# Reordering the last quarter of an HGRN2 scan beside the output projection that follows it

## The chip, the cores and the metric

The kernel runs on one core of a Trainium2 chip. The metric is the device time of one execution in microseconds (us), the median of three runs. A core has a matrix engine (TensorE, "PE"), VectorE ("DVE"), ScalarE ("ACT"), GpSimd ("POOL") and SyncE ("SP"), which here issues the DMAs. Each engine works through its own list of instructions in order, and engines wait for each other on semaphores.

## The reference

A two-layer encoder trunk on 512 tokens of width 1024, in float32. Each layer is a half-step SwiGLU FFN, a token mixer and another half-step FFN, each with an RMSNorm before and after it. The mixer of layer 0 is latent attention, that of layer 1 a bidirectional HGRN2 (a gated linear recurrence). The change touches the HGRN2 mixer:

```
q, z_fw, z_bw, i, g = split(h @ w_in, 5)            # each 512 x 1024
log_f = logaddexp(log(lb), log1p(-lb) + log_sigmoid(z));  k = -expm1(log_f);  q = silu(q)
o = gated_chunk_scan(q, k, i, log_f)                # per direction, S_t = diag(f_t) S_(t-1) + k_t v_t^T, o_t = S_t^T q_t
o = o_forward + flip(o_backward)                    # 8 heads of 128
o = rmsnorm(o, out_norm) * silu(g)                  # per head
return o.reshape(B, S, 1024) @ w_o
```

## The kernel before, in words

**Layout.** Activations stand as 8 chunks of 128 features by 512 tokens. A float32 product is made of three single-pass products: each weight tile (128 x 1024, 512 KB) is loaded by SP into `raw`, ACT rounds it to `w_hi` (`hi_part`, L1035), and DVE or POOL subtract to get `w_lo` (`split`, L1404 on DVE, L466 on POOL). `mm3` (L514 to L516) multiplies hi by hi, hi by lo and lo by hi. One weight tile against 8 chunks is 24 matmuls, a `project()`.

**The HGRN2 sub-layer** has 48 weight tiles: 40 of the input projection (tiles 0 to 39, ten for each of four quarters of two heads) and 8 of the output projection (tiles 40 to 47). The recurrence is computed as scores: a block's scores are built level by level, for masks of width 1, 2, 4, 8, 16 (`masked(n, m)`, 128 small matmuls, L787) and then in blocks of 64, 128, 256 and 512 (`within_64`, `within_128`, `within_256`, `across`, L800 to L836). After each masked level DVE takes the scores out of psum (`keep`, L1615, COPY_PREDICATED into `nearest`) and multiplies the gates of the next level into queries, keys and gates (`update(n, m)`, L1595, L1597, L1600). `values` (L851 to L854) gives the output of a head, `o_statistics` (L873) its sum of squares, ACT the root (`take_root`, L1047), DVE the reciprocal (`reciprocals`, L1371), PE spreads it over the partitions (`widen_o`, L605), and DVE applies it (`normed_output`, L1630). ACT then rounds the head (`o_hi`, L1239) and DVE makes its low part (`o_low`, L1635), which signals `chunk_ready`.

**The last quarter.** While quarter 3 goes through its levels, heads 0 to 5 are already complete up to that rounding, and PE fills the gaps between levels with the output projection: `output_step(h)` waits for `o_low(h)` (`chunk_ready`) and multiplies chunk h into the tiles 40 to 43, which have four psum banks open. In the kernel before, `output_step(0)` and `(1)` work on three tiles (9 matmuls), step 2 brings in tile 43 and catches up (18 matmuls), and steps 3 to 7 have 12. A fifth tile (44) is held in a bank of its own (`fifth_step(h)`, 3 matmuls each): two of its steps stand ahead of `across(3, 0)`, one behind it, the others between the last statistics. Tiles 45 to 47 are whole projects at the end.

**What sets the order.** Nothing is scheduled by the machine or by a planner: each engine's order is the order of the calls in its block of the code, and a wait holds up everything behind it on that engine. Weight tiles stand in a ring of four slots. Two tiles of each sub-layer, and the tiles in `LATE`, have slots elsewhere. A tile's DMA is issued when the tile before it in its slot has been used (`w_free`).

## Time and profile before

| | |
|---|---|
| median of 3 runs | 2186.23 us (2184.65 to 2186.97) |
| profiled execution | 2186.97 us, its span 2185.2 us |
| granted TensorE clock, mean | 0.978 |
| PE busy | 2086.0 us, 95% |
| DVE, ACT, POOL busy | 897.7, 679.5, 664.1 us |
| HGRN2 stage up to its last output matmul | about 1420 to 1791.75 us of the span |

A timeline row gives the start (us from the span's start), the duration, engine, line and operation, what is written and read with the shapes, how many instructions were merged (x), and in brackets how long the engine had been idle before it and what released it. Matmuls overlap, so that the distance from one start to the next counts, not the duration. PE, busy 95%, is read for its gaps and for its clock. Float32 matmuls of the scores count double in the trace (x128 there is x64 in the listing of the program).

### The profile page before, as it was taken

Reading aid. Unit: us, or ns where it says so; the run is one execution under the profiler, and the core shown is the slowest. Engines: PE = TensorE matmul, PEld = TensorE weight load, DVE = VectorE, ACT = ScalarE, POOL = GpSimd, SP = SyncE. Lnnn points to the kernel's source line nnn. Section 1 sums busy time; section 2 is a strip of 40 time slices with the busy share of each in tenths; the row PEclk is TensorE's granted clock in tenths of the full one; section 3 lists DMA queues with packets and bytes.
Section 4 is the critical chain, followed back from the end, with each engine's and each line's share of the span. In section 5 each row is a group of like instructions: output and inputs, shape, how many; then the busy total and the mean of one; then the engine's idle time right before and its main releaser. Section 6 shows DMA issues by size and latency. Waiting matters only on the chain.

```text
span 2185.2 us, 30679 instructions
## 1 busy us (share of the span) xinstructions
PE 2086.0 (95%) x12456; PEld 1685.3 (77%) x12456; DVE 897.7 (41%) x1208; ACT 679.5 (31%) x905; POOL 664.1 (30%) x286
## 2 busy tenths in 40 slices
PE   6999999788899999999999999999999989999997
PEld 5888888654478888887888888778888777888885
DVE  4433421674436333213533311455646746333212
ACT  4222222413333222223222222354544333222221
POOL 2444444120032444442344444200000012444441
PEclk9999999799999999999999999999999999999998
DMA  4222233110022222332222233222212112222332
GB/s 145 87 96 96 94 96 99 68 48 1 1 96 68 96 96 96 92 96 91 86 94 93 94 98 96 75 88 68 66 54 69 60 68 68 95 93 95 94 99 72
DMA packets 51641, 179.57 MB, mean 82 GB/s; under 512 B 5729, under 2 KB 5985, under 8 KB 51553
## 3 DMA queue, kind: packets, MB, share of 16 engines
q1 hardware_dynamic: 51552, 178.30, 25.0%
q8 instruction: 66, 1.08, 0.2%
q14 instruction: 23, 0.18, 0.0%
HBM read 176.18 MB, written 2.10 MB: 82 GB/s over the span
## 4 chain that ended last, share of the span: by engine, by line
PE 89%; DVE 7%; ACT 3%; issue 1%; DMA 1%; SPq 0%; DVEq 0%; ACTq 0%
PE psum L514 27%; PE psum L516 27%; PE psum L515 27%; PE psum L732 1%; PE psum L787 1%; DVE att L1543 1%; PE psum L605 1%; DVE prob L1555 1%; PE psum L725 1%; PE psum L836 1%; DVE xt L1389 0%; DVE t_a L1384 0%; DMA const<-consts 0%; PE psum L851 0%; PE psum L854 0%
## 5 line engine op out<-in xcount | busy, mean ns | idle before, releaser
L466 POOL TENSOR_TENSOR w_lo<-raw,w_hi 128x1024 fp32r<-128x1024 f32 (+1 forms) x282 | 663.9, 2355 | 1489.2 <-ACT w_hi L1035 1489.1
L514 PE MATMUL psum<-xg_hi,w_hi 128*128 128x512 f32 x1896 | 757.6, 400 | 40.2 <-DMA const<-consts 15.9
L516 PE MATMUL psum<-xg_hi,w_lo 128*128 128x512 f32 x1896 | 748.3, 395 | 0.0
L515 PE MATMUL psum<-xg_lo,w_hi 128*128 128x512 f32 x1896 | 746.6, 394 | 0.0
L1035 ACT ACTIVATE w_hi<-raw 128x1024 fp32r<-128x1024 f32 (+1 forms) x339 | 350.8, 1037 | 895.9 <-DMA raw<-w_up 463.9
L514 PEld LDWEIGHTS psum<-xg_hi,w_hi 128*128 128x128 f32 x1896 | 360.1, 190 | 121.3 <-DVE xg_lo L1395 17.6
L516 PEld LDWEIGHTS psum<-xg_hi,w_lo 128*128 128x128 f32 x1896 | 359.6, 190 | 80.7
L515 PEld LDWEIGHTS psum<-xg_lo,w_hi 128*128 128x128 f32 x1896 | 360.4, 190 | 77.4 <-issue 0.2
L514 PE MATMUL psum<-hid_hi,w_hi 128*128 128x512 f32 x704 | 273.9, 389 | 0.0
L516 PE MATMUL psum<-hid_hi,w_lo 128*128 128x512 f32 x704 | 273.9, 389 | 0.0
L515 PE MATMUL psum<-hid_lo,w_hi 128*128 128x512 f32 x704 | 273.9, 389 | 0.0
L1443 DVE TENSOR_TENSOR t_b<-psum,r_pre 128x512 f32<-128x512 f32 x100 | 69.1, 691 | 353.5 <-PE psum L516 352.8
L1462 DVE COPY y<-psum 128x512 f32<-128x512 f32 x48 | 33.2, 692 | 410.1 <-PE psum L516 409.8
L516 PEld LDWEIGHTS psum<-hid_hi,w_lo 128*128 128x128 f32 x704 | 132.2, 188 | 27.6
L515 PEld LDWEIGHTS psum<-hid_lo,w_hi 128*128 128x128 f32 x704 | 132.2, 188 | 27.4
L514 PEld LDWEIGHTS psum<-hid_hi,w_hi 128*128 128x128 f32 x704 | 132.2, 188 | 27.3
L1443 DVE TENSOR_TENSOR t_a<-psum,r_pre 128x512 f32<-128x512 f32 x100 | 69.1, 691 | 152.3 <-PE psum L516 132.2
L1450 DVE TENSOR_TENSOR t_d<-t_c,t_b 128x512 f32<-128x512 f32 x88 | 117.2, 1332 | 16.0 <-ACT t_c L1079 6.2
L1079 ACT ACTIVATE t_c<-t_a 128x512 f32<-128x512 f32 x88 | 55.7, 633 | 145.3 <-DVE t_a L1443 145.3
L1404 DVE TENSOR_TENSOR w_lo<-raw,w_hi 128x1024 fp32r<-128x1024 f32 x57 | 69.7, 1223 | 11.2 <-ACT w_hi L1035 9.9
L1454 DVE TENSOR_TENSOR hid_lo<-t_d,hid_hi 128x512 f32 (+1 forms) x88 | 69.3, 787 | 10.7 <-DVE hid_hi L1452 2.4
L1470 DVE TENSOR_TENSOR sqsum<-sqsum,sq 128x512 f32<-128x512 f32 x36 | 43.3, 1204 | 25.2 <-ACT sq L1042 25.2
(170 smaller groups left out, 1306.3 us busy)
## 6 DMA issues: line engine op xcount, KB each, us to landing
raw<-w_up SPq DMA_DIRECT2D x176, 512.0 KB, 3.2
raw<-w_down SPq DMA_DIRECT2D x64, 512.0 KB, 3.5
raw<-w_hgrn SPq DMA_DIRECT2D x48, 512.0 KB, 3.3
raw<-w_down SPq DMA_DIRECT2D x32, 384.0 KB, 3.1
raw<-w_mla SPq DMA_DIRECT2D x19, 512.0 KB, 3.3
xt<-x_t SPq DMA_DIRECT2D x8, 256.0 KB, 6.6
out<-xt SPq DMA_DIRECT2D x8, 256.0 KB, 2.0
sq<-positions SPq DMA_DIRECT2D x1, 256.0 KB, 9.5
```

What stands on the lines that cost most here:

```text
L466: pool.tensor_tensor(w_lo[slot][:, 0:n], raw[slot][:, 0:n], w_hi[slot][:, 0:n].bitcast(F32), ALU.subtract).then_inc(w_ready, 1)
L514: first = pe.matmul(ps, w_hi[slot][:, at:at + n], hi, start=start, stop=False)
L515: pe.matmul(ps, w_hi[slot][:, at:at + n], lo, start=False, stop=False)
L516: return first, pe.matmul(ps, w_lo[slot][:, at:at + n], hi, start=False, stop=stop)
L1035: act.activation(w_hi[slot][:, 0:n], raw[slot][:, 0:n], ACT.Copy).then_inc(hi_made, 1)
L1079: act.activation(t_c[:, :], t_a[:, :], ACT.Silu).then_inc(silu_done, 1)
L1404: dve.tensor_tensor(w_lo[slot][:, :], raw[slot][:, :], w_hi[slot][:, :].bitcast(F32), ALU.subtract).then_inc(lo_made, 1)
L1443: dve.tensor_tensor(dst, bank(), r_pre[:, :], ALU.mult).then_inc(drained, 1)
L1450: dve.tensor_tensor(t_d[:, :], t_c[:, :], t_b[:, :], ALU.mult).then_inc(dve_step, 1)
L1454: dve.tensor_tensor(hid_lo[:, f, :], t_d[:, :], hid_hi[:, f, :].bitcast(F32), ALU.subtract).then_inc(hidden_ready, 1)
L1462: dve.tensor_copy(y[:, j, :], bank()).then_inc(drained, 1)
L1470: dve.tensor_tensor(sqsum[:, :], sqsum[:, :], src, ALU.add).then_inc(sq_added, 1)
```

## The change

The diff reorders calls of the HGRN2 sub-layer on PE, ACT, DVE and POOL; the number of matmuls stays the same.

- **PE.** The statistics' spread `widen_o(2, 0)` moves ahead of `output_step(0)`. All output steps have 12 matmuls, on four tiles from step 0 on. `widen_o(2, 1)` moves ahead of `output_step(1)`. The fifth tile begins only after `widen_o(3, 0)`: `fifth_step(0..2)` there, `(3, 4)` behind `output_step(6)`, `(5, 6)` behind `widen_o(3, 1)`, and it now has unit bank 7, while the last statistics have bank 6.
- **DVE.** In the last quarter `keep(3, 2)`, `update(3, 2)` and the reciprocals come first, then the eviction of tile 39, the splits of tiles 42 and 43, and `o_low(0)`. `o_low(1)`, `(2)`, `(3)` stand behind `update(3, 4)`, `(3, 8)`, `(3, 16)` instead of ahead of the `keep` of that level. The split of tile 46 leaves DVE.
- **POOL** makes the split of tile 46 too, which is no longer in `LATE` and so takes the slot of tile 40.
- **ACT** takes the root for heads 4 and 5 before the gate of head 7, the first `o_hi` come after that gate; `hi_part` of tile 46 moves behind `o_hi(7)`, ahead of `square_y(0)`; at the stage's begin the rounding of tile 8 comes after two gates instead of four.

```diff
@@ -110,7 +110,7 @@
 FFN_TILES = UP_TILES + DOWN_TILES
 HGRN_TILES = QUARTERS * QUARTER_TILES + KB
 HGRN_OUT = QUARTERS * QUARTER_TILES
-LATE = (HGRN_OUT + RING, HGRN_OUT + RING + 1, HGRN_OUT + RING + 2)
+LATE = (HGRN_OUT + RING, HGRN_OUT + RING + 1)
 TILES_OF = {"ffn": FFN_TILES, "mla": MLA_TILES, "hgrn": HGRN_TILES}
 SUBLAYERS = [("ffn", 0, 0, 1), ("mla", 0, 2, 3), ("ffn", 1, 4, 5),
              ("ffn", 2, 6, 7), ("hgrn", 0, 8, 9), ("ffn", 3, 10, 11)]
@@ -285,8 +285,8 @@
         STAT, WIDE, SCORE, WIDE_KV = 2, 3, 4, 7
         ENTRY_BANKS = (0, 1, 4, 5, 6, 7)
         LONG_RING = (0, 1, 4, 5)
-        MASKED_BANK, FIFTH_BANK, UNIT_BANKS = 6, 6, (7, 2)
-        TAIL_BANKS = 3, UNIT_BANKS[UNITS % 2]
+        MASKED_BANK, UNIT_BANKS, TAIL_BANKS = 6, (7, 2), (3, 6)
+        FIFTH_BANK = UNIT_BANKS[UNITS % 2]
 
         cols_in = sem("cols_in")
         const_in = sem("const_in")
@@ -490,8 +490,9 @@
                 else:
                     for _ in range(PAIR):
                         split()
-                    skip(HGRN_TILES - ENTRY - EXTRA - PAIR - 1)
-                    split()
+                    skip(HGRN_TILES - ENTRY - EXTRA - 2 * PAIR)
+                    for _ in range(PAIR):
+                        split()
 
         @block.tensor
         def _(pe):
@@ -880,21 +881,18 @@
                         pe.wait_ge(chunk_new, normed + PAIR * n + h)
                     widen(h * TB, bank)
 
-                def output_step(h, tiles, banks, begins=(0, 0, 0, 2)):
+                def output_step(h, tiles, banks, last_head=HEADS - 1):
 
                     pe.wait_ge(chunk_ready, chunk.next())
                     for g in range(RING):
-                        if begins[g] > h:
-                            continue
-                        if begins[g] == h:
+                        if h == 0:
                             tiles.append(open_tile(by_dve=True))
                             banks.append(open_group(LONG_RING))
-                        for c in range(h + 1) if begins[g] == h else (h,):
-                            first, last = mm3(banks[g], (tiles[g], c * P, P), xg_hi[:, c, :], xg_lo[:, c, :],
-                                              c == 0, c == HEADS - 1)
-                            if c == g == 0:
-                                tile_before_is_free(first)
-                        if h == HEADS - 1:
+                        first, last = mm3(banks[g], (tiles[g], h * P, P), xg_hi[:, h, :], xg_lo[:, h, :],
+                                          h == 0, h == last_head)
+                        if h == g == 0:
+                            tile_before_is_free(first)
+                        if h == last_head:
                             if g:
                                 first.then_inc(w_free, 1)
                             last.then_inc(group_done, 1)
@@ -936,11 +934,12 @@
                     project()
                     o_statistics(n, range(PAIR), tail)
                     masked(n + 1, 2, closing=n + 2 == QUARTERS)
+                    if n + 2 < QUARTERS:
+                        project()
+                    pe.wait_ge(recip_made, recips.next())
+                    widen_o(n, 0, tail)
                     if n + 2 == QUARTERS:
                         break
-                    project()
-                    pe.wait_ge(recip_made, recips.next())
-                    widen_o(n, 0, tail)
                     masked(n + 1, 4)
                     project()
                     widen_o(n, 1, tail)
@@ -949,11 +948,9 @@
                 n = QUARTERS - 1
                 tiles, banks = [], []
                 output_step(0, tiles, banks)
-                pe.wait_ge(recip_made, recips.next())
-                widen_o(n - 1, 0, tail)
                 masked(n, 4)
+                widen_o(n - 1, 1, tail)
                 output_step(1, tiles, banks)
-                widen_o(n - 1, 1, tail)
                 masked(n, 8)
                 output_step(2, tiles, banks)
                 masked(n, 16)
@@ -963,41 +960,38 @@
                 within_128(n)
                 output_step(5, tiles, banks)
                 within_256(n)
-                fifth = open_scores()
-                fifth_slot = open_tile(by_dve=True)
-                bank_free.more += 1
-
-                def fifth_step(h):
-
-                    first, last = mm3(fifth, (fifth_slot, h * P, P), xg_hi[:, h, :], xg_lo[:, h, :],
-                                      h == 0, h == HEADS - 1)
-                    if h == HEADS - 1:
-                        first.then_inc(w_free, 1)
-                        last.then_inc(group_done, 1)
-
-                fifth_step(0)
-                fifth_step(1)
                 across(n, 0)
-                fifth_step(2)
                 values(n, 0)
                 across(n, 1)
                 o_statistics(n, (0,), TAIL_BANKS[0])
                 values(n, 1)
                 pe.wait_ge(recip_made, recips.next())
                 widen_o(n, 0, TAIL_BANKS[0])
-                fifth_step(3)
-                fifth_step(4)
+                fifth = psum[:, FIFTH_BANK, :]
+                fifth_slot = open_tile(by_dve=True)
+                bank_free.more += 1
+
+                def fifth_step(heads):
+
+                    for h in heads:
+                        first, last = mm3(fifth, (fifth_slot, h * P, P), xg_hi[:, h, :], xg_lo[:, h, :],
+                                          h == 0, h == HEADS - 1)
+                    if h == HEADS - 1:
+                        first.then_inc(w_free, 1)
+                        last.then_inc(group_done, 1)
+
+                fifth_step(range(3))
                 o_statistics(n, (1,), TAIL_BANKS[1])
                 output_step(6, tiles, banks)
+                fifth_step(range(3, 5))
                 pe.wait_ge(recip_made, recips.next())
                 widen_o(n, 1, TAIL_BANKS[1])
-                fifth_step(5)
-                fifth_step(6)
+                fifth_step(range(5, 7))
                 output_step(7, tiles, banks)
-                fifth_step(7)
+                fifth_step(range(7, 8))
                 project()
-                project()
-                project(by_dve=False)
+                for _ in range(PAIR):
+                    project(by_dve=False)
 
             pe.wait_ge(const_in, 16)
             for s, (kind, _, _, _) in enumerate(SUBLAYERS):
@@ -1241,12 +1235,12 @@
                 hi_part()
                 gate(0, 0)
                 gate(0, 1)
+                hi_part()
                 gate(0, 2)
                 gate(0, 3)
                 hi_part()
                 query(0)
                 query(1)
-                hi_part()
                 out_of_psum.more += PAIR
                 values_out(0, 0)
                 hi_part()
@@ -1287,20 +1281,16 @@
                 n = QUARTERS - 1
                 hi_part()
                 output_gate(n, 0)
-                hi_part()
-                act.wait_ge(drained, out_of_psum.count + 1)
-                o_hi(0)
                 take_root([(0, CELLS, P)], TAIL_BANKS[0])
+                hi_part()
                 output_gate(n, 1)
-                o_hi(1)
-                o_hi(2)
-                o_hi(3)
+                hi_part()
+                for head in range(4):
+                    o_hi(head)
                 hi_part()
                 o_hi(4)
                 o_hi(5)
                 nearest_out(n)
-                hi_part()
-                hi_part()
                 hi_part()
                 within_64_out()
                 within_128_out()
@@ -1314,14 +1304,15 @@
                 take_root([(TB, TB, P)], TAIL_BANKS[1])
                 o_hi(HEADS - 1)
                 wide.more += HEADS
+                hi_part()
                 square_y(0)
+                hi_part()
                 square_y(1)
-                hi_part()
                 square_y(2)
+                hi_part()
                 square_y(3)
                 hi_part()
                 square_y(4)
-                hi_part()
                 square_y(5)
                 hi_part()
                 square_y(6)
@@ -1695,16 +1686,11 @@
                     evict()
                     split(s, t + 15)
                     gated_output(n, 1)
-                    if n + 2 == QUARTERS:
-                        split(s, t + 16)
-                        evict()
-                        o_low(0)
                     keep(n + 1, 2)
                     update(n + 1, 2)
                     reciprocals(CELLS)
-                    if n + 2 < QUARTERS:
-                        evict()
-                        split(s, t + 16)
+                    evict()
+                    split(s, t + 16)
                     t += QUARTER_TILES
                     if n + 2 == QUARTERS:
                         break
@@ -1715,29 +1701,29 @@
                     split(s, t + 7)
 
                 n = QUARTERS - 1
-                o_low(1)
+                split(s, t + 7)
+                o_low(0)
                 normed_output(n - 1, 0, TAIL_BANKS[0])
                 keep(n, 3)
                 update(n, 4)
-                split(s, t + 7)
-                o_low(2)
+                o_low(1)
                 normed_output(n - 1, 1, TAIL_BANKS[0])
                 keep(n, 4)
                 update(n, 8)
-                o_low(3)
+                o_low(2)
                 keep(n, 5)
                 update(n, 16)
+                o_low(3)
                 o_low(4)
-                o_low(5)
                 dve.wait_ge(unit_done, UNIT_COUNT["64", n, 0])
                 update(n, 32)
+                o_low(5)
                 split(s, t + 8)
                 dve.wait_ge(unit_done, UNIT_COUNT["128", n, 0])
                 update(n, 64)
                 split(s, t + 9)
                 dve.wait_ge(unit_done, UNIT_COUNT["256", n, 1])
                 update(n, 128)
-                split(s, t + 10)
                 gated_output(n, 0)
                 reciprocals(TB)
                 normed_output(n, 0, TAIL_BANKS[0])
```

What this makes of each engine's list is seen at three places. DVE, from the reciprocals of heads 4 and 5 on, in the levels of the last quarter, before the change. `xg_lo<-y,xg_hi` is `o_low`, `y<-y,psum` is `normed_output`, `nearest` is `keep`, the three rows below it are `update`:

```order
L1371 RECIPROCAL recip<-root 128x8
L1635 TENSOR_TENSOR xg_lo<-y,xg_hi 128x512
L1630 TENSOR_TENSOR y<-y,psum 128x512
L1615 COPY_PREDICATED nearest<-const,psum 128x256
L1595 TENSOR_TENSOR q_lev_64<-q_lev_64,gates_65 128x128x4 x2
L1597 TENSOR_TENSOR k_lev_63<-k_lev_63,gates_65 128x128x2x4
L1600 TENSOR_TENSOR gates_b<-gates_65 128x2x128
L1404 TENSOR_TENSOR w_lo_77<-raw_76,w_hi_78 128x1024
L1635 TENSOR_TENSOR xg_lo<-y,xg_hi 128x512
```

Here the first `xg_lo` is head 1, `o_low(0)` stands five rows further up. The same stretch of DVE after the change:

```order
L1362 RECIPROCAL recip<-root 128x8
L1434 TENSOR_TENSOR t_b<-psum,r_pre 128x512
L1395 TENSOR_TENSOR w_lo_86<-raw_85,w_hi_87 128x1024
L1395 TENSOR_TENSOR w_lo_77<-raw_76,w_hi_78 128x1024
L1626 TENSOR_TENSOR xg_lo<-y,xg_hi 128x512
L1621 TENSOR_TENSOR y<-y,psum 128x512
L1606 COPY_PREDICATED nearest<-const,psum 128x256
L1586 TENSOR_TENSOR q_lev_64<-q_lev_64,gates_65 128x128x4 x2
L1588 TENSOR_TENSOR k_lev_63<-k_lev_63,gates_65 128x128x2x4
L1591 TENSOR_TENSOR gates_b<-gates_65 128x2x128
L1626 TENSOR_TENSOR xg_lo<-y,xg_hi 128x512
```

The first `xg_lo` is now head 0, behind the eviction and two splits, and head 1 comes after the whole update of the level.

PE, from the statistics of heads 4 and 5 on (L873, L874 after the change) into the first output step, before:

```order
L873 MATMUL psum<-const,middle 128x1 x8
L787 MATMUL psum<-q_lev_64,k_lev_63 32x8x2 x64
L514 MATMUL psum<-xg_hi,w_hi_81 128x512
L515 MATMUL psum<-xg_lo,w_hi_81 128x512
L516 MATMUL psum<-xg_hi,w_lo_80 128x512
```

and after the change:

```order
L874 MATMUL psum<-const,middle 128x1 x8
L788 MATMUL psum<-q_lev_64,k_lev_63 32x8x2 x64
L606 MATMUL psum<-const,recip 128x128 x4
L515 MATMUL psum<-xg_hi,w_hi_81 128x512
L516 MATMUL psum<-xg_lo,w_hi_81 128x512
```

The spread of the reciprocals now stands between the level of width 2 and the first output step.

PE, from `within_256` (L824) over `across` (L836) to `values` (L851), before:

```order
L824 MATMUL psum<-q_lev_64,k_lev_63 128x128 x8
L514 MATMUL psum<-xg_hi,w_hi_96 128x512
L515 MATMUL psum<-xg_lo,w_hi_96 128x512
L516 MATMUL psum<-xg_hi,w_lo_95 128x512
L514 MATMUL psum<-xg_hi,w_hi_96 128x512
L515 MATMUL psum<-xg_lo,w_hi_96 128x512
L516 MATMUL psum<-xg_hi,w_lo_95 128x512
L836 MATMUL psum<-q_lev_64,k_lev_63 128x256 x4
L514 MATMUL psum<-xg_hi,w_hi_96 128x512
L515 MATMUL psum<-xg_lo,w_hi_96 128x512
L516 MATMUL psum<-xg_hi,w_lo_95 128x512
```

and after the change:

```order
L825 MATMUL psum<-q_lev_64,k_lev_63 128x128 x8
L837 MATMUL psum<-q_lev_64,k_lev_63 128x256 x4
L852 MATMUL psum<-near,v_hgrn_70 128x128
L853 MATMUL psum<-middle,v_hgrn_70 128x128
L854 MATMUL psum<-far,v_hgrn_70 128x128
```

The nine matmuls of the fifth tile have left this place.

## Rows read from the trace of the kernel before

**Rows 1.** Page part 1: busy time, share of the span, instructions.
```profile
PE 2086.0 (95%) x12456; PEld 1685.3 (77%) x12456; DVE 897.7 (41%) x1208; ACT 679.5 (31%) x905; POOL 664.1 (30%) x286
```

**Rows 2.** Waits of PE, 1711 to 1775 us: total, times, longest.
```profile
PE psum L514 <- DVE xg_lo L1635: 3.9, 3, 2.3
```

**Rows 3.** Windows of PE: length, busy (count), granted clock, DMA share, GB/s.
```profile
1714.20:1716.54 2.34, 0.00 (x1) 0.77 0.96 313
1716.54:1722.28 5.74, 5.74 (x67) 0.50 0.59 231
1722.28:1775.20 52.92, 49.09 (x678) 1.00 0.04 11
```

**Rows 4.** Timeline of PE, end of level 2, first output step.
```profile
1712.77 1.43 PE L787 MATMUL psum<-q_lev,k_lev 128*32 128x16 f32 x128
1716.54 0.80 PE L514 MATMUL psum<-xg_hi,w_hi 128*128 128x512 f32 x1 [2.34 <-DVE xg_lo L1635]
...
1720.12 0.63 PE L516 MATMUL psum<-xg_hi,w_lo 128*128 128x512 f32 x1
```

**Rows 5.** Timeline of DVE, same levels.
```profile
1716.40 0.44 DVE L1615 COPY_PREDICATED nearest<-const,psum 128x256 f32<-128x256 uint32 x1
...
1719.94 0.20 DVE L1371 RECIPROCAL recip<-root 128x8 f32<-128x8 f32 x1
...
1723.31 0.45 DVE L1615 COPY_PREDICATED nearest<-const,psum 128x256 f32<-128x256 uint32 x1 [0.98 <-PE psum L787]
...
1726.59 1.22 DVE L1404 TENSOR_TENSOR w_lo<-raw,w_hi 128x1024 fp32r<-128x1024 f32 x1
1727.73 0.68 DVE L1635 TENSOR_TENSOR xg_lo<-y,xg_hi 128x512 fp32r<-128x512 f32 x1
...
1729.05 0.46 DVE L1615 COPY_PREDICATED nearest<-const,psum 128x256 f32<-128x256 uint32 x1
...
1732.21 0.69 DVE L1635 TENSOR_TENSOR xg_lo<-y,xg_hi 128x512 fp32r<-128x512 f32 x1
```

**Rows 6.** Timeline of ACT, 1717 to 1721 us.
```profile
1718.58 0.63 ACT L1194 ACTIVATE y<-t_b 128x512 f32<-128x512 f32 x1
...
1720.68 1.04 ACT L1035 ACTIVATE w_hi<-raw 128x1024 fp32r<-128x1024 f32 x1
```

**Rows 7.** Timeline of PE, from `within_64` to `across(3, 0)`.
```profile
1737.34 0.75 PE L800 MATMUL psum<-q_lev,k_lev 128*32 128x32 f32 x64
1738.11 0.50 PE L514 MATMUL psum<-xg_hi,w_hi 128*128 128x512 f32 x1
...
1740.74 0.40 PE L516 MATMUL psum<-xg_hi,w_lo 128*128 128x512 f32 x1
...
1745.10 1.95 PE L824 MATMUL psum<-q_lev,k_lev 128*128 128x128 f32 x16
...
1749.57 1.99 PE L836 MATMUL psum<-q_lev,k_lev 128*128 128x256 f32 x8 [1.13 <-DVE k_lev L1597]
```

**Rows 8.** Timelines of PE, ACT and DVE, end of the sub-layer.
```profile
1771.49 0.50 PE L514 MATMUL psum<-xg_hi,w_hi 128*128 128x512 f32 x1 [0.84 <-DVE xg_lo L1635]
...
1773.22 0.63 ACT L1042 ACTIVATE sq<-y 128x512 f32<-128x512 f32 x1 [2.58 <-DVE y L1462]
...
1775.92 1.06 ACT L1035 ACTIVATE w_hi<-raw 128x1024 fp32r<-128x1024 f32 x1 [0.22 <-DMA raw<-w_hgrn]
...
1789.66 1.40 DVE L1470 TENSOR_TENSOR sqsum<-sqsum,sq 128x512 f32<-128x512 f32 x1 [0.70 <-ACT sq L1042]
...
1792.02 0.69 DVE L1462 COPY y<-psum 128x512 f32<-128x512 f32 x1 [0.96 <-PE psum L516]
```

**Rows 9.** L1470 in 1770 to 1795 us: min, median, max ns.
```profile
L1470 DVE TENSOR_TENSOR sqsum<-sqsum,sq x6: 692/1400/2166, 1775.7 to 1789.7; 128x512 f32<-128x512 f32 x6
```

**Rows 10.** Timelines of ACT and PE, the stage's begin.
```profile
1442.21 1.04 ACT L1035 ACTIVATE w_hi<-raw 128x1024 fp32r<-128x1024 f32 x1
...
1446.69 0.66 PE L863 MATMUL psum<-const,v_raw 128*128 128x128 f32 x4 [1.53 <-DVE v_raw L1443]
```

4 lines of the change are left out of this document (2 added, 2 removed).

## The prediction, made before the changed kernel ran

> **What bounds the kernel now.** I read the page's busy times first. PE is busy 95% of the span [rows 1], so an edit counts by what it does to PE's gaps or to PE's clock. The list of PE's waits in the last quarter comes next: nearly all of its idle time ends with an `xg_lo` of DVE, the low part of a head that an output step needs, and that is only 3.9 us in three waits [rows 2]. The windows then show what a gap costs beyond itself. PE stood still for 2.34 us from 1714.20 on, and the granted clock fell to 0.50 and stayed there for 5.74 us of unbroken work, until 1722.28. From there it was 1.00 for 52.9 us, in which PE idled 3.8 us in all, 1.13 at most in one gap [rows 3, 7]. The levels of the last quarter are a dialogue: PE makes the scores of a level, DVE takes them out and updates queries, keys and gates. PE's output steps fill the time in which DVE answers. Whether they can do so depends on where their low part stands in DVE's list.
>
> **The first output step.** `masked(3, 2)` ends at 1712.77 + 1.43 = 1714.20 [rows 4]. In the kernel before, DVE made `o_low(0)` ahead of taking these scores out, and step 0 began at 1716.54. Now `keep`, `update` and the reciprocals come first: 0.1 to begin and 3.54 from the `keep` at 1716.40 to the reciprocal at 1719.94 [rows 5], so the reciprocal is at 1717.8. The eviction of tile 39 follows at 1717.9 and takes 0.69 (as `y<-psum` does [rows 8]). ACT makes the gate from it (0.63) and only then rounds tile 43 (1.04) [rows 6], to about 1720.3. DVE splits tile 42 meanwhile, waits half a microsecond, splits tile 43 (1.14 from start to start [rows 5]) and makes `o_low(0)` (0.68), ending at 1722.1. Step 0 starts at 1722.2, **5.7 us late**. The spread in between is PE's only work since 1714.2.
>
> **The levels.** A level's scores must be out, and its update made, before the next low part. From the end of the scores to the next output step that is 0.1, then 3.28 for `keep` and `update` (1723.31 to 1726.59), 0.68 for the low part and 0.06 to start PE: 4.1 us. For the level of width 8 it is 3.16 up to the low part (1729.05 to 1732.21), so 4.0, and I take 3.9 for width 16 by the same shrinking [rows 5]. PE has nothing but a spread of some 0.4 us to put there, and that only once. So three gaps of 3.7 to 4.0 us arise that were not there. An output step has 12 matmuls: 1738.11 to 1740.74 are eleven starts and the twelfth adds 0.23, 2.86 us at the full clock [rows 7]; the scores behind it take 1.43 [rows 4]. At the full clock, then: step 0 at 1722.2, step 1 at 1722.2 + 4.29 + 4.1 = 1730.6, step 2 at 1738.9, step 3 at 1747.1, the end of `within_64` at 1747.1 + 2.86 + 0.77 = 1750.7. From there DVE still leads, by the same chain as before (update, low part, split, update, update), and the way from the end of `within_64` (1738.09) to `across(3, 0)` (1749.57) was 11.5 us [rows 7]. That puts `across(3, 0)` at 1762.2, **12.6 us late**. The 24 + 12 matmuls of steps 0 to 2 are as many as before; in the kernel before they lay where DVE was busy, now they alternate with it.
>
> **The clock.** Each of these gaps is longer than the one after which the clock was seen at 0.50. At that clock the starts were 0.43 apart instead of 0.23: nine matmuls from 1716.54 to 1720.55 [rows 4]. Twelve would take 5.3 us instead of 2.86, 2.4 more; if the clock comes back within the step it is less, and 1.7 is my lower end (eight or nine of the twelve at the low clock). I take 2.2 for each of the steps 0 to 3, **8.8 us** (6.8 to 9.7). The kernel before paid for one such stretch itself, and its row of 1749.57 has that in it.
>
> The Trainium skill, "TensorE: Matmul & The Clock Gate", section "HAM oscillation", says that a kernel whose matmul bursts alternate with waits starts every burst cold and pays for the transition each time. The trace has it once in this quarter, the drop of rows 3. By that rule the time is the sum below; with one drop only it is the first rival.
>
> **The fifth tile.** Two of its steps stood in the gap in front of `across(3, 0)`, between the start of `within_256` at 1745.10 and 1749.57 [rows 7], and one behind it. Without them nothing is lost there at once, since DVE's update sets that start, but PE's gap grows from 1.13 to about 2.7 us. The nine matmuls have to be made later, between the last statistics, where PE had one gap of 0.84 us [rows 8]. They cost 0.34 + 8 x 0.23 = 2.2 us there, and a gap of about 1 us is left ahead of step 7, since the low part of head 7 takes as long as before from its spread on. I take **2.0** (1.5 to 2.4). The 2.7 us gap may bring the low clock back under `across` and `values`: nothing if it doesn't, up to 4.0 if it covers both; by the row it is nearest to (2.34 us of idle time, low clock behind) I take **1.8**.
>
> **Tile 46.** It now takes the slot of tile 40, which is free only when step 7 is under way. In the kernel before, tile 47 came that way: step 7 started at 1771.49, and the rounding of tile 47 began at 1775.92, having waited for its DMA [rows 8]. ACT squared y(0) at 1773.22 ahead of it. Now the rounding of 46 stands ahead of that square. Counted from step 7, the square moves from +1.73 to +5.43 (rounding at +4.43, 1.0 from start to start), 3.7 later, and with it DVE's chain of evictions and sums. That chain was already only just in time: its last sum ended at 1791.06, and the last eviction, which waits for PE, began at 1792.02 [rows 8]. The slack is 0.93, so PE's statistics come 3.7 - 0.93 = **2.8 us** later. Below: 0, if the chain catches up. Above: 4.3, with one more sum stretched.
>
> The sums of this chain took 692 to 2166 ns [rows 9]. The Trainium skill, "SBUF — State Buffer", section "Who interferes with whom", says that DVE and GpSimd share a pair of ports as an exclusive lock, the loser blocking wholly. By it a fifth GpSimd split in this chain would hold up one more sum, by up to 1.5 us, which no row here separates from other causes.
>
> **The stage's begin.** Rounding tile 8 after two gates lets DVE go on earlier. PE's gap of 1.53 us ended at 1446.69 with `v_raw` [rows 10]. That value now comes in time, but the scores right behind need the queries, which ACT has at nearly the same moment as before, since the rounding of tile 9 now stands ahead of them. I take **-0.35** (-0.5 to +0.3).
>
> **The sum.** 12.6 + 8.8 + 2.0 + 1.8 + 2.8 - 0.35 = 27.65 us. The profiled execution took 2186.97 us, so it would be 2214.6. The median is 0.74 under the profiled one, so 2213.9: about **2214 us**. All low ends together give 12.6 + 6.8 + 1.5 + 0 + 0 - 0.5 = 20.4 (2206.6), all high ends 12.6 + 9.7 + 2.4 + 4.0 + 4.3 + 0.3 = 33.3 (2219.5).
>
> **Rivals.**
> - *The clock drops only once*, at the long gap ahead of step 0, and holds through gaps of 4 us. For it: between 1722.28 and 1775.20 PE idled 3.8 us in all and the clock stayed at 1.00. Against it: the largest single gap there was 1.13. It gives 12.6 + 2.3 + 2.0 + 0 + 2.8 - 0.35 = 19.4, 2205.6 us.
> - *The clock stays low from 1716 to the whole projects.* For it: the bursts between gaps are some 6.7 us long at the low clock, hardly more than the 5.74 us that it took to come back. Steps 4 to 7 and the fifth tile are 72 matmuls at 0.20 more each, 14.4 us, and the scores and values between them some 7: 27.65 - 1.8 + 21 = 47, about 2233 us.
> - *The steps aren't held up, and the change is no loss.* The mechanism would be that DVE's answer hides under PE's larger steps: 12 matmuls are 0.7 us longer than 9, and no step would then wait. The 2.34 us ahead of step 0, its slow clock (nine times 0.20) and the 0.35 at the begin come back: 4.5 us, 2181.7 us. It decides at the point where `keep`, `update` and low part together take less than PE has between the scores and the next step. It has 0.4 us there against 4.1 [rows 5]; the steps come behind the wait, not ahead of it. Only if the order on DVE did not bind could it be.
> - *The tail chain is no loss.* 27.65 - 2.8 = 24.9, 2211 us. It lies inside the range.
>
> **How the numbers follow.** The forecast with its bounds, the last rival with it, 0.85; the clock dropping once 0.06; the clock staying low 0.05; no loss 0.02; and 0.02 for a time at which the gains and losses cancel. 2206 to 2220 holds about 0.85 of this, and I keep it, since the bounds of the unknown costs make it. A measurement of this kernel can tell 0.2%, 4.4 us, from no change. Faster by more 0.02, within it 0.02, slower by more 0.96.
>
> **What would show it.** In the profile of the changed kernel PE's waits for `xg_lo` rise from 3.9 us to about 15, in four of 3 to 4 us, one ahead of each of the steps 0 to 3, and the windows over these steps have a clock near 0.5 to 0.7. `across(3, 0)` comes some 21 us later than at 1749.57 and has a gap near 2.7 in front. The square of y(0) waits behind the rounding of a `raw<-w_hgrn` tile, and PE waits ahead of the last statistics. PE's busy time rises with the slow clock, though its count stays the same. I would be wrong if an output step began sooner than 3 us after its level's scores, or if the clock in these windows was near 1.

## The result, and the profile after

The changed kernel takes 2219.49 us (median; 2217.58 to 2219.75), the kernel before beside it 2185.44 (2183.28 to 2186.97). The ratio is 1.0154, 95% interval 1.0137 to 1.0172: 34.05 us slower. 27.65 were predicted (2214 us, range 2206 to 2220). The sign and the main waits came as forecast, and the time is inside the range, but at its upper edge, 5.5 us above the forecast: one term of the sum, tile 46, was mis-sized by 6.0 us, and went beyond its own bound.

The profiled execution took 2221.97 us (span 2220.2), 35.0 more than that of before. Page part 1 of the changed kernel, to be read against [rows 1]:

```profile
PE 2099.1 (95%) x12456; PEld 1694.1 (76%) x12456; DVE 896.6 (40%) x1207; ACT 679.4 (31%) x905; POOL 666.1 (30%) x287
```

The count of matmuls is the same, yet PE is busy 13.1 us longer: that part of the loss is matmuls at the lower clock. The rest, about 22 us, is idle time. DVE has one instruction fewer and POOL one more, the split of tile 46.

The waits of PE in the changed kernel, 1711 to 1815 us (waited for: total, times, longest), answer to [rows 2]:

```profile
PE psum L515 <- DVE xg_lo L1626: 15.2, 5, 4.0
PE psum L515 <- DVE y L1453: 5.4, 1, 5.4
PE psum L606 <- DVE recip L1362: 3.9, 1, 3.9
PE psum L837 <- DVE k_lev L1588: 2.5, 1, 2.5
```

3.9 us in three waits for a low part have become 15.2 in five. The second row is one that the prediction doesn't have: PE waits 5.4 us for an eviction, `y<-psum`, behind the output steps.

The windows over PE's output steps 0 to 3, from each start to the next scores, then from `across(3, 0)` on (length, busy (count), granted clock, DMA share, GB/s):

```profile
1714.06:1722.00 7.94, 1.11 (x5) 0.50 0.52 194
1722.00:1727.42 5.42, 5.42 (x13) 0.50 0.00 0
1733.10:1738.32 5.22, 5.22 (x13) 0.53 0.00 0
1743.74:1748.76 5.02, 5.02 (x13) 0.55 0.00 0
1754.04:1759.05 5.01, 5.01 (x13) 0.56 0.00 0
1759.05:1771.21 12.16, 9.64 (x138) 1.00 0.01 2
1771.21:1780.48 9.27, 8.49 (x41) 0.63 0.01 2
```

Each of the four steps follows a gap and runs at the lower level of the clock, 1.2 GHz, nearly throughout: 5.0 to 5.4 us instead of the 2.97 that the same twelve matmuls take at the full clock (e4 below). After 1759 PE goes from step 3 to the next units without a gap and has 2.4 GHz. After the gap of 2.52 us in front of `across` it is low again for most of 9 us here; the same gap is followed by the full clock in e1 below.

To locate the loss I measured distances inside each trace, from the start of `masked(3, 2)`. That start itself lies anywhere from 1707.7 to 1716.1 us in the profiles of kernels whose program is the same up to there, or nearly, so absolute times mislead by several us. "Eviction of y(7)" is the last row of kind `y<-psum`, "last spread" the last `widen` of the sub-layer.

| us | before | after | longer by |
|---|---|---|---|
| `masked(3, 2)` to `across(3, 0)` | 36.80 | 58.58 | 21.78 |
| `across(3, 0)` to step 7 | 21.92 | 26.54 | 4.62 |
| step 7 to the eviction of y(7) | 20.53 | 29.33 | 8.80 |
| from there to the last spread | 3.44 | 3.10 | -0.34 |
| sum | 82.69 | 117.55 | 34.86 |

The first two rows were predicted as 21.4 and 3.8, the third as 2.8. That row is the miss. In the timeline of DVE, changed kernel, step 7 starts PE at 1797.75, and then:

```profile
1798.75 0.69 DVE L1453 COPY y<-psum 128x512 f32<-128x512 f32 x1 [1.05 <-PE psum L517]
1803.88 2.15 DVE L1458 COPY sqsum<-sq 128x512 f32<-128x512 f32 x1 [4.43 <-ACT sq L1036]
1806.06 0.69 DVE L1453 COPY y<-psum 128x512 f32<-128x512 f32 x1
...
1824.62 2.43 DVE L1461 TENSOR_TENSOR sqsum<-sqsum,sq 128x512 f32<-128x512 f32 x1 [4.22 <-ACT sq L1036]
1827.08 0.69 DVE L1453 COPY y<-psum 128x512 f32<-128x512 f32 x1
```

and in the timelines of ACT, POOL and PE of the same kernel:

```profile
1802.27 1.06 ACT L1029 ACTIVATE w_hi<-raw 128x1024 fp32r<-128x1024 f32 x1 [5.37 <-DMA raw<-w_hgrn]
1803.23 0.61 ACT L1036 ACTIVATE sq<-y 128x512 f32<-128x512 f32 x1
...
1823.01 1.06 ACT L1029 ACTIVATE w_hi<-raw 128x1024 fp32r<-128x1024 f32 x1 [4.50 <-DMA raw<-w_up]
...
1803.40 2.34 POOL L466 TENSOR_TENSOR w_lo<-raw,w_hi 128x1024 fp32r<-128x1024 f32 x1 [370.06 <-ACT w_hi L1029]
...
1801.07 0.39 PE L517 MATMUL psum<-xg_hi,w_lo 128*128 128x512 f32 x1
1806.90 0.76 PE L515 MATMUL psum<-xg_hi,w_hi 128*128 128x512 f32 x1 [5.44 <-DVE y L1453]
```

How to read it: ACT has nothing to do for 5.37 us, since the rounding of tile 46 waits for its DMA, and the square of y(0) stands behind it. DVE waits 4.43 us for that square, makes the first copy into `sqsum`, and only then evicts y(1). PE has run out of work at 1801.46 and its first whole project, tile 45, waits until y(1) is evicted, by the count of its semaphore; the bank that it writes was tile 40's, which y(0) had freed at 1799.44. It starts at 1806.90, at the low clock (0.76 and 0.63 instead of 0.47 and 0.39). In the kernel before the same rows had no room either; its timeline of DVE and PE:

```profile
1773.89 0.43 DVE L1467 COPY sqsum<-sq 128x512 f32<-128x512 f32 x1 [0.70 <-ACT sq L1042]
1774.35 0.69 DVE L1462 COPY y<-psum 128x512 f32<-128x512 f32 x1
...
1775.18 0.47 PE L514 MATMUL psum<-xg_hi,w_hi 128*128 128x512 f32 x1
```

That eviction ended at 1775.04 and tile 45 began 0.14 us later. So its slack was as good as none, while the prediction looked only at the last eviction, which had 0.96 (its row in [rows 8]; the prediction has 0.93).

### The profile page after: what moved, and what is told of

Its sections match the earlier page's. It is cut to its first block, busy times and chain, and to the rows that moved or that the text cites. A ratio compares the mean times of both kernels' runs of the same rounds, so it can differ in the third digit from the quotient of the medians.

```text
span 2220.2 us, 30677 instructions
## 1 busy us (share of the span) xinstructions
PE 2099.1 (95%) x12456; PEld 1694.1 (76%) x12456; DVE 896.6 (40%) x1207; ACT 679.4 (31%) x905; POOL 666.1 (30%) x287
## 4 chain that ended last, share of the span: by engine, by line
PE 89%; DVE 7%; ACT 3%; issue 1%; DMA 1%; SPq 0%; DVEq 0%; ACTq 0%
PE psum L515 27%; PE psum L517 27%; PE psum L516 27%; PE psum L733 1%; PE psum L788 1%; DVE att L1534 1%; DVE prob L1546 1%; PE psum L606 1%; PE psum L837 1%; PE psum L726 1%; DVE xt L1380 0%; DVE t_a L1375 0%; PE psum L852 0%; PE psum L710 0%; DMA const<-consts 0%
## 5 line engine op out<-in xcount | busy, mean ns | idle before, releaser
L515 PEld LDWEIGHTS psum<-xg_hi,w_hi 128*128 128x128 f32 x1896 | 363.1, 192 | 139.6 <-DVE xg_lo L1386 17.7
```

The source lines that it names most:

```text
L515: first = pe.matmul(ps, w_hi[slot][:, at:at + n], hi, start=start, stop=False)
```

## The experiments

Each kernel was timed beside the kernel before. The ratio says how a kernel stands to the kernel before; what a step changed is read from the trace too, as the distance from `masked(3, 2)` to the last spread ("the stage": 82.69 us before, 117.55 after). The theory is the sum of the prediction with the tile 46 term corrected: low parts late in DVE's list (length and clock), the fifth tile, and the chain behind the rounding of tile 46.

**e1, the low parts of heads 1 to 3 early again (from the changed kernel).**

```diff
                 o_low(0)
+                o_low(1)
                 normed_output(n - 1, 0, TAIL_BANKS[0])
                 keep(n, 3)
                 update(n, 4)
-                o_low(1)
+                o_low(2)
                 normed_output(n - 1, 1, TAIL_BANKS[0])
                 keep(n, 4)
                 update(n, 8)
-                o_low(2)
+                o_low(3)
                 keep(n, 5)
                 update(n, 16)
-                o_low(3)
                 o_low(4)
```

> The changed kernel, but on DVE o_low(1), o_low(2) and o_low(3) stand ahead of the keep of their level again, as in the kernel before. Theory (the place of the low part in DVE's list makes the gaps of steps 1 to 3): the gaps of 3.5 to 4.0 us ahead of steps 1, 2 and 3 go (11.4 us), and most of the slow clock in these three steps (3 x 2.2 us). By the rows, across(3, 0) comes at about 1753.6 instead of 1771.2, so the time falls by some 17 us to 2202 (2199 to 2206). Rival (DVE has the same work in any order, and it is the sum of that work that bounds the levels): less than 5 us is won, 2215 or more, and the gaps reappear as PE waiting for k_lev.

Measured: 2199.59 us, ratio 1.0068 [1.0051, 1.0085]; the stage is 18.3 us shorter. Its list of PE's waits, same columns:

```profile
PE psum L515 <- DVE y L1453: 5.6, 1, 5.6
PE psum L606 <- DVE recip L1362: 3.9, 1, 3.9
PE psum L515 <- DVE xg_lo L1626: 3.8, 2, 2.9
```

The three gaps ahead of steps 1 to 3 are gone, the one ahead of step 0 stays. `across(3, 0)` comes 17.7 us sooner and the way to step 7 is 2.8 shorter; behind step 7 2.3 are lost again, in the chain of tile 46, which this edit doesn't touch (30.93 us to the eviction of y(7) instead of 29.33). DVE does the same work, so it isn't the amount of it that holds PE up but its order. The gap of 2.52 us ahead of `across` is still there, and yet the clock stays up in and behind it:

```profile
1748.39:1750.91 2.52, 0.00 (x1) 1.00 0.01 3
1750.91:1760.00 9.09, 8.00 (x52) 1.00 0.01 2
```

**e5, the late low parts alone, in the kernel before.** This is the reverse of e1: `o_low(1)`, `(2)`, `(3)` go behind `update(n, 4)`, `(n, 8)`, `(n, 16)`, and nothing else changes.

> The kernel before with one part of the change alone: on DVE o_low(1), o_low(2) and o_low(3) stand behind the update of their level instead of ahead of its keep. Theory (this order alone makes three gaps of about 4 us and their slow clock): step 3 comes at about 1749.4 instead of 1734.17, and with a slow clock in it the time rises by 17 us, to 2201 (2198 to 2205). Rival (the levels are bound by DVE's work and not by its order): less than 5 us more, 2190 or less.

Measured: 2201.29 us, ratio 1.0078 [1.0064, 1.0093]; the stage is 14.8 us longer, with three gaps of 4.13, 4.00 and 3.86 us. Its list of waits:

```profile
PE psum L514 <- DVE xg_lo L1635: 14.3, 4, 4.1
```

From both sides, three moved lines make about half of the whole loss.

**e4, PE kept busy in the gaps (from the changed kernel).** 83 matmuls into psum banks that are free at the time, with no effect on the output, where PE waits.

```diff
+                def filler(count, bank):
+
+                    for _ in range(count):
+                        pe.matmul(psum[:, bank, :], xg_hi[:, 7, 0:P], xg_hi[:, 7, :], start=True, stop=True)
...
+                filler(15, 7)
                 output_step(0, tiles, banks)
```

(15 more ahead of the spread before it, 14, 15 and 15 ahead of steps 1 to 3, 9 ahead of `across(3, 0)`.)

> The changed kernel with 83 further matmuls (128x512, their results unused, in free psum banks) in PE's gaps: 15 ahead of the spread for heads 4 and 5, 15 ahead of output step 0, 14, 15 and 15 ahead of steps 1, 2 and 3, and 9 ahead of across(3, 0). At the full clock they fit the gaps (15 x 0.23 = 3.4 us). Theory (the gaps cost their length and, beside it, a slow clock): the gaps' length stays, the clock stays at 1.00, output steps 0 to 3 take 2.9 us instead of 5.0 to 5.4 (9.2 us less) and the work after across about 3 us less: 2207.5 (2205 to 2212). Rival (the clock is of no account, since DVE sets the pace): no gain, or a loss of up to 5 us where a filler runs over its gap.

Measured: 2208.59 us, ratio 1.0115 [1.0098, 1.0132], 10.9 us less than the changed kernel, though it does 83 matmuls more. The windows over the same four steps:

```profile
1718.68:1721.65 2.97, 2.97 (x14) 1.00 0.00 0
1727.20:1730.16 2.96, 2.96 (x12) 1.00 0.00 0
1735.59:1738.55 2.96, 2.96 (x12) 1.00 0.02 6
1743.84:1746.82 2.98, 2.98 (x12) 1.00 0.00 0
```

(The first of them begins with the end of the last filler: step 0 itself starts at 1718.81.) The waits' length and their clock are thereby split. `across(3, 0)` comes 8.07 us sooner than in the changed kernel, and the way from it to step 7 is 2.85 shorter. The first fillers overran their gap, since they ran at the low clock themselves, though PE had no gap between them and the scores ahead of them:

```profile
1708.48:1709.91 1.43, 1.43 (x130) 0.94 0.16 40
1709.91:1713.80 3.89, 3.89 (x12) 0.58 0.98 335
```

So step 0 came 10.33 us after `masked(3, 2)` instead of 9.37, and of the 21.78 us, 13.71 - 0.96 = 12.8 are length and 9.0 clock. The prediction had 12.6 and 8.8. The low clock of steps 1 to 3 is thereby shown to go with their gaps. Ahead of step 0 the clock fell without a gap, and with the fillers it came back (1.00 from 1713.80 to 1718.68); that it stayed low there in the changed kernel is the gaps' part.

**e2, tile 46 as before (from the changed kernel).**

```diff
-LATE = (HGRN_OUT + RING, HGRN_OUT + RING + 1)
+LATE = (HGRN_OUT + RING, HGRN_OUT + RING + 1, HGRN_OUT + RING + 2)
...
                 wide.more += HEADS
-                hi_part()
                 square_y(0)
-                hi_part()
                 square_y(1)
...
                 update(n, 128)
+                split(s, t + 10)
```

(The rounding goes back in front of `within_64_out`, and POOL's split of 46 goes.)

> The changed kernel, with everything about weight tile 46 as in the kernel before: a slot of its own, its split on DVE, its rounding early on ACT, so that y(0) and y(1) are squared at once. Theory (the whole lengthening from output step 7 to the last eviction, 20.5 us before and 29.3 us after, is tile 46): 8.8 us less, 2210.7 (2209 to 2213), and PE's wait of 5.44 us ahead of the first whole project goes. Rival (what was predicted, 2.8 us): 2216.7.

Measured: 2209.02 us, ratio 1.0115 [1.0098, 1.0132]; the stage is 10.4 us shorter. Step 7 to the eviction of y(7) is 20.52, as in the kernel before (20.53), and the wait for `y` is gone. So the whole 8.80 us of the third row are this edit. The other 1.9 us of the stage lie ahead of `across`, where in this execution some steps had a little less of the low clock: not an effect of the tile. Timeline of DVE in this kernel:

```profile
1795.15 0.43 DVE L1457 COPY sqsum<-sq 128x512 f32<-128x512 f32 x1 [0.70 <-ACT sq L1035]
1795.62 0.69 DVE L1452 COPY y<-psum 128x512 f32<-128x512 f32 x1
```

**e3, one eviction less to wait for (from the changed kernel).** The fifth tile's bank is counted in front of the last project instead of in front of the fifth tile, so that tile 45 waits for the eviction of y(0) alone.

```diff
                 fifth_slot = open_tile(by_dve=True)
-                bank_free.more += 1
...
                     project(by_dve=False)
+                bank_free.more += 1
```

> The changed kernel, but the fifth tile is no longer counted among those that hold the four ring banks, so that the first whole project waits for one eviction (y(0)) instead of two (y(0) and y(1)). The bank it writes was tile 40's, which y(0) frees. Theory (PE's 5.44 us wait is this count, and the late square of y(0) reaches PE by it): the wait shrinks to nothing, the load that waits for tile 46's slot starts 5.5 us sooner, and the last eviction comes about 5 us sooner: 2214.4 (2213 to 2216). Rival (the chain of squares and sums bounds the end anyway): 0 to 1 us, 2219.

Measured: 2214.7 us, ratio 1.0145 [1.0128, 1.0162]; the stage is 3.5 us shorter. Its list of waits has

```profile
PE psum L584 <- DVE sqsum L1461: 4.2, 1, 4.2
PE psum L515 <- DVE y L1453: 0.4, 1, 0.4
```

Tile 45 now starts without a wait (the 0.4 us are tile 46's, which waits for y(1)), so it was the count of evictions that had let PE wait for y(1). But at the end PE waits 4.2 us for the sum of squares, 2.3 more than the 1.9 of the changed kernel. DVE's chain is late at two places, and PE had taken the first toll.

**e8, squares first (from the changed kernel).** Tile 46 stays where the change has it; only ACT's order is other.

```diff
                 wide.more += HEADS
-                hi_part()
                 square_y(0)
-                hi_part()
                 square_y(1)
+                hi_part()
                 square_y(2)
...
                 square_y(4)
+                hi_part()
                 square_y(5)
```

> The changed kernel with ACT's order alone mended at the end: y(0) and y(1) are squared ahead of the rounding of tile 46 and y(2) ahead of that of tile 47. Tile 46 keeps the slot of tile 40 and its split on POOL. Theory (the wait of 5.44 us is ACT's order; the slot costs something of its own, since the next sub-layer's third tile can be loaded only when tile 46 is used up, and its rounding then holds up the square of y(6)): PE's 5.44 us wait goes, the last square is still 2 to 3.5 us late, so 2213 (2211.5 to 2214.5), while undoing all about tile 46 gave 2209.0. Rival 1 (it is all ACT's order): 2209 to 2210.5. Rival 2 (it is the slot and POOL): 2217 or more.

Measured: 2215.93 us, ratio 1.0139 [1.0125, 1.0154]: above the expected range by 1.4. In the trace it gains more than by the median: step 7 to y(7) is 22.51, 6.8 less than in the changed kernel and 2.0 more than in e2. The wait for `y` is gone. Timeline of ACT:

```profile
1816.69 1.06 ACT L1029 ACTIVATE w_hi<-raw 128x1024 fp32r<-128x1024 f32 x1 [2.64 <-DMA raw<-w_up]
1817.66 0.61 ACT L1036 ACTIVATE sq<-y 128x512 f32<-128x512 f32 x1
```

This is the second toll. The slot in which tile 46 now lies is that of the third tile of the next sub-layer. It comes free later, that tile's rounding waits 2.64 us for its DMA (4.50 in the changed kernel, the ACT row of 1823.01), and the square of y(6) stands behind it, so that PE waits 2.1 us for the last sum. So of the 8.8 us some 6.8 are the order on ACT, and 2.0 are left with the slot and with POOL's split of tile 46, both of which e8 keeps; no run separates the two. Behind y(7) e8 is 1.1 us longer than the changed kernel (4.24 instead of 3.10), so that up to the last spread it gains 5.7.

**e6, the first step alone (from the kernel before).** Step 0 behind `update(3, 2)` and two splits, twelve matmuls in each step, the order on ACT, and the stage's begin; the low parts 1 to 3, the fifth tile and tile 46 as before.

```diff
                     gated_output(n, 1)
-                    if n + 2 == QUARTERS:
-                        split(s, t + 16)
-                        evict()
-                        o_low(0)
                     keep(n + 1, 2)
...
                 n = QUARTERS - 1
+                split(s, t + 7)
+                o_low(0)
                 o_low(1)
```

> The changed kernel with the low parts, tile 46 and the fifth tile as in the kernel before, so that what is left of the change is the first output step behind the reciprocals and with four tiles (and the rounding of tile 8 at the stage's begin). Theory (the first step comes 5.6 us later; the four-tile steps give back a part, as the run with early low parts showed: 40.9 us from the scores of width 2 to across, 36.8 before): 4 us over the kernel before, 2189 (2187 to 2191). Rival (the changes feed each other: without the late low parts and tile 46 the late first step is taken up by DVE's slack): within 1 us of the kernel before.

Measured: 2186.83 us, ratio 1.0012 [1.0004, 1.0021], 2.2 us by the medians; the stage is 3.7 longer (and the begin, which lies outside it, 0.7 shorter). The time is 0.2 under the expected range: `across(3, 0)` is only 4.0 late, so the levels behind absorb part of step 0's 5.6 us while their low parts are early.

**e7, the fifth tile alone (from the kernel before).** All its matmuls behind `widen_o(3, 0)`, in the places of the changed kernel.

```diff
                 within_256(n)
-                fifth = open_scores()
...
-                fifth_step(0)
-                fifth_step(1)
                 across(n, 0)
-                fifth_step(2)
...
+                fifth_step(range(3))
                 o_statistics(n, (1,), TAIL_BANKS[1])
```

> The kernel before with the fifth tile alone moved behind the spread of head 6's reciprocals, and in the unit bank. Theory: its nine early matmuls cost 2.0 us behind it, PE's gap ahead of across grows from 1.13 to about 2.5 us, and if the clock stays up there that is all: 2187.4 (2186.5 to 2188.5). Rival (the 2.5 us gap lowers the clock under across and values, as in the changed kernel): 2189 to 2191.

Measured: 2187.39 us, ratio 1.0006 [0.9997, 1.0015]: the time alone doesn't tell it from nothing. In the trace `across(3, 0)` has the same 2.52 us gap in front as in the changed kernel, and the way to step 7 is 25.26 instead of 21.92. e1 and e4, in which the clock behind that gap is full, have 23.70 and 23.69: 1.8 us are the moved matmuls, and the clock is 1.6 here, where the theory had it stay up, and 2.8 in the changed kernel. The stage is 2.9 us longer in all. The profiled execution was the longest of this kernel's (2192.90 us), so the others may have had less of the low clock.

The four parts measured singly make 14.8 (e5) + 3.7 (e6) + 2.9 (e7) + 8.5 (rows three and four of the table, given back in e2) = 29.9 of 34.9 us. Of the missing 5.0, 1.2 are the clock behind `across` just told, and 1.6 the part of step 0's delay that e6 absorbs (`across` 4.0 later there, step 0 5.6). The other 2.2 stay open.

**e9, the kernel before with its own first gap made smaller.** The rows of before show 2.34 us of idle time ahead of step 0 and a slow step behind it [rows 3]. Here DVE evicts tile 39, splits tile 42 and makes `o_low(0)` ahead of the last gated output of quarter 2.

```diff
                     split(s, t + 15)
-                    gated_output(n, 1)
                     if n + 2 == QUARTERS:
-                        split(s, t + 16)
                         evict()
+                        split(s, t + 16)
                         o_low(0)
+                    gated_output(n, 1)
                     keep(n + 1, 2)
```

> The kernel before with one edit that the result suggests: on DVE the eviction of tile 39 and the split of tile 42, with o_low(0) behind them, go ahead of gated_output(2, 1), the opposite direction to the change. Theory (the low part of head 0 sets the start of step 0, and a gap over 2 us brings the slow clock): DVE's gating of 0.8 us leaves the way and the eviction comes 1.9 us earlier, so the gap ahead of step 0 is about 0.9 us instead of 2.34, and the clock stays at 1.00: nine matmuls, a spread and a level of scores at the full clock, 2.5 us. From the scores of width 2 to across 32.9 us instead of 36.8; time 2180.8 (2179.5 to 2183). Rival (the gain is given back at the next waits on DVE, k_lev and xg_lo, which stood 0.5 and 0.7 us): half of it, 2182.7. Rival 2: no change.

Measured: 2182.32 us, ratio 0.9992 [0.9983, 1.0001]; by time no different from the kernel before, and inside the expected range. The stage is 2.0 us shorter (1.7 of it ahead of `across`), half of the 3.9 that were expected, as the rival had it. The gap went from 2.34 to 0.83 us, the clock did not follow. The windows of PE over `masked(3, 2)` with the gap, and over step 0:

```profile
1710.94:1713.20 2.26, 1.43 (x129) 1.00 0.45 143
1713.20:1717.67 4.47, 3.91 (x9) 0.62 0.99 351
```

**e11, fillers in that gap (from the kernel before).** `filler(9, 7)`, as in e4, ahead of `output_step(0)`.

> The kernel before with nine further matmuls (128x512, results unused) in PE's 2.34 us gap ahead of step 0 (9 x 0.23 = 2.1 us). The gap's length stays. Theory (the slow clock of 6.8 us behind that gap costs about 2.5 us): 2.5 us less from the scores of width 2 to across (34.3 instead of 36.8), time 2182.1. Rival (DVE sets the pace there, so that PE's slow matmuls are hidden): less than 1 us.

Measured: 2183.11 us, ratio 0.9997 [0.9988, 1.0006]: missed. From `masked(3, 2)` to `across(3, 0)` it is 35.77 us, 1.0 shorter than in the kernel before instead of 2.5. The windows of PE over the scores with the first fillers, over the scores alone and over the fillers alone, and the timeline:

```profile
1709.79:1713.56 3.77, 3.77 (x134) 0.65 0.66 217
1709.79:1711.22 1.43, 1.43 (x129) 0.88 0.12 26
1711.22:1714.20 2.98, 2.98 (x13) 0.50 0.98 341
1709.79 1.55 PE L787 MATMUL psum<-q_lev,k_lev 128*32 128x16 f32 x128
1711.26 3.73 PE L907 MATMUL psum<-xg_hi 128*128 128x512 f32 x9
1714.83 0.39 PE L514 MATMUL psum<-xg_hi,w_hi 128*128 128x512 f32 x1
```

PE is busy for all of the first window, and the granted clock is 0.65 in it: it fell in the scores, with no gap to fall in, and the fillers had the slow stretch. They ran over the gap by 1.27 us, so that step 0 started at 5.04 instead of 3.77 behind the scores, and then took 2.38 us at the full clock instead of 4.00. What PE did ahead of the fall were the small matmuls of statistics and scores (128x1 and 128x16); that these are its cause is not shown. So the slow step 0 of the kernel before is not the price of its 2.34 us gap alone, as the prediction read [rows 3]: without the gap the clock fell too, and came back by 1714.83.

**e10, e9 and the begin of the changed kernel together.** ACT rounds tile 8 after two gates.

```diff
                 gate(0, 1)
+                hi_part()
                 gate(0, 2)
...
                 query(1)
-                hi_part()
```

> As the run before it, with the change's rounding of tile 8 after two gates at the stage's begin as well. Theory (that part of the change gains, as its gap there of 1.01 us against 1.53 shows): 0.3 us less than the run before it, which only the trace can tell: the scores of the first quarter start sooner after the last entry group. Rival: nothing, or a loss, as the queries come later.

Measured: 2181.04 us, ratio 0.9989 [0.9980, 0.9998]. It is faster than both kernels, by 2 to 3 us over the one before, which is at the border of what can be told. Expected was a gain of 0.3 from the begin. From the statistics to the first scores the begin takes 22.22 us (22.89 in before and in e9, 22.19 in the changed kernel): the one part of the change that pays, worth 0.7. Its step 0 was at the low clock from end to end:

```profile
1707.70:1709.94 2.24, 1.42 (x129) 0.82 0.41 112
1709.94:1714.39 4.45, 4.21 (x9) 0.50 1.01 373
```

The first of these windows has a gap of 0.82 us at its end, as in e9 (0.83), where the clock was still 1.00: where exactly the clock falls differs from one execution to the next.

## Why the prediction came out as it did

- **Step 0, 5.7 us late.** It starts 9.37 us after `masked(3, 2)` instead of 3.77: 5.60. Right.
- **Three replies of DVE of 4.1, 4.0, 3.9 us.** PE's gaps were 3.54 (it had a slow spread of 0.65 to fill in), 3.99 and 3.86. Right, and e1 and e5 show them to come from the place of `o_low` alone.
- **`across(3, 0)` late by 12.6 in length.** 12.8 by e4. Right.
- **Clock of steps 0 to 3, 8.8.** 9.0 by e4. Both rivals on the clock are out: it was low in all four steps (0.50 to 0.56) and came back to 1.00 behind step 3. The cause that the prediction gives, the gap, is shown for steps 1 to 3 (e1, e4). For step 0 it is half right: in e4 and e11 the clock fell at the same place with no gap, so that [rows 3] don't show what a gap of 2.34 us costs; but without the gaps it came back ahead of step 0. That the size of 2.2 a step, worked out from that stretch, fits gaps of 4 us is in part luck. "HAM oscillation" of the Trainium skill's page "TensorE: Matmul & The Clock Gate", weighed in the prediction, is what the rows of steps 1 to 3 show: each burst behind a gap of 3.5 to 4.0 us ran at the low clock. Behind 2.52 us it was so in the changed kernel and not in e1.
- **The fifth tile's matmuls, 2.0.** 1.8.
- **The clock under `across`, 1.8.** 26.54 - 23.70 = 2.8, inside the bounds of 0 and 4.0 but 1.0 too small. The same gap of 2.52 us cost 1.6 in e7 and nothing in e1, so no single size was to be had from [rows 3]; why it differs stays open.
- **Tile 46, 2.8. This is the step that failed: 8.8.** The first half of the working held: the square of y(0) moved from +1.73 to +5.48 after step 7 (+5.43 predicted). Then the prediction set DVE's delay of 3.7 us off against the slack of the *last* eviction. The chain has more waiters than that. (1) Tile 45 is a whole project, waits for two evictions, since the fifth tile's bank counts, and had 0.14 us of slack; y(1) was evicted at +8.31 instead of +2.86. That is 5.4 us of standing still and a restart at 1.2 GHz. (2) The first copy into `sqsum` took 2.15 us instead of 0.43, beside POOL's new split. (3) The slot that tile 46 now occupies is the next sub-layer's, whose rounding then waits for its DMA and holds up the square of y(6). e3 shows (1) singly. e8 leaves (3) together with POOL's split; (2) rests on the rows alone. The bound of 4.3 was wrong for the same reason: it too was counted at the chain's last member.
- **The begin, -0.35.** -0.7, outside its bounds of -0.5 and +0.3, to the good.
- **The range.** That it held is luck in part. Tile 46 went 4.5 us beyond its bound, and the measured 2219.49 is where all high ends together stood (2219.5); the other terms happened to leave room for it.
- **No loss.** It would have needed DVE's reply hidden under the larger steps. The steps stand behind the reply, and PE had no more than the spread to do there.

The sum with the measured terms: 12.8 + 9.0 + 1.8 + 2.8 + 8.8 - 0.3 (behind y(7)) - 0.7 = 34.2, against 35.0 between the two profiled executions and 34.05 between the medians.

## What to carry to other kernels

In lists that are worked through in order, price a move by what the moved item now stands behind: three 0.7 us operations, put behind the 3.3 us update of their level, cost 15 to 18 us (e5, e1), some 6 of it through the clock of the work that waited (5.22 + 5.02 + 5.01 for three steps of 2.97). For a chain that is delayed, list every waiter on it, with the counts that its semaphores want, and look for the one with the least slack rather than for the last; then ask whose slot or bank the moved item takes, as the bill may come in the next stage. If a gap of several us can't be avoided, idle matmuls in it can pay: 83 of them made this kernel 10.9 us faster than without, if less fast than the right order did.

## What the hardware showed unexpectedly

**The clock fell without a gap.** In e11 PE was busy for all of 3.77 us, with score matmuls of 16 columns behind statistics of 1 column and then the fillers, and the mean granted clock was 0.65: 0.88 over the scores, 0.50 behind them. In e4 it was 0.94 and 0.58 at the same place. In e10 it was 0.82 in a window of scores with a gap of 0.82 us at its end, in e9 1.00 in the same one. And a gap need not bring it down: behind the 2.52 us ahead of `across` it was 0.63 in the changed kernel and 1.00 in e1. A slow stretch behind a gap need not be the gap's doing.

**DVE beside POOL.** The sum and copy of `sqsum` are short with POOL idle, and longer the more of one of its splits still lies ahead of them. The copy of 1803.88 ended at 1806.03, 0.29 us after POOL's split (1803.40 to 1805.74), and took 2.15 us; in e2, with POOL idle, 0.43. The sum of 1824.62 took 2.43 beside POOL's split of 1824.14 to 1826.50, and one with POOL idle 0.69. The evictions `y<-psum`, which read psum, took 0.69 beside POOL and without it. The Trainium skill, "SBUF — State Buffer", section "Who interferes with whom", has it that DVE and GpSimd share one pair of ports, that whoever comes first keeps it for a whole instruction, and that DVE operations with at most one SBUF input outside the two-port modes don't contend. By these rows the trace agrees: an added split on POOL costs a DVE operation up to 1.7 us if it meets one of the wrong kind (2.15 - 0.43, 2.43 - 0.69).
